# The ALiBi and band mask moves from a VectorE product behind the exponential to an identity matmul ahead of it

## The edit

The mask tile holds logarithms: minus 8 times the ALiBi penalty inside the band, -32768 outside. Ahead of a tile's score matmuls TensorE multiplies the identity with this tile, 128x512 in one matmul, into the score bank; the scores accumulate on it. The exponential (scale 0.125) writes bf16 straight into the buffer that the value product reads. VectorE's product and its semaphore are gone. The value product waits for the exponential, the exponential for the value product ten tiles back. The place of the three f32 buffers now gives six more bf16 ones, and there are ten in all. `LAG` stays 3.

```diff
+NPT = 10
+MASKED = -32768.0
...
-    EXPT = tiles("expt", 3, [128, 512], F32)
     PT = tiles("pt", 4, [128, 512], BF16)
+    PX = sb("px", [128, 6, 512], BF16)
+    EXPT = [PX[:, 2 * i:2 * i + 2, :].rearrange("p a b -> p (a b)").bitcast(F32) for i in range(3)]
+    PBB, TMPB = PT[0:2], PT[2:4]
+    PT = PT + [PX[:, i, :] for i in range(6)]
...
             elif what == "score":                                    # TensorE
+                q.wait_ge(d_mats, 32)
+                q.wait_ge(d_mask, 16)
+                psum_free(q, u.st_old)
+                pe.matmul(PS[3 + u.st][:, :].rearrange("p (a c) -> p a c", c=256), lhsT=identB[:, :],
+                          rhs=BIAS[:, u.hg, :].unsqueeze(1).to_broadcast([128, 2, 256]), start=True, stop=False, skip_group_check=True)
...
-                psum_free(q, u.st_old)
                 q.wait_ge(s_qzero, 2)
                 q.wait_ge(s_q3zero, 2)
                 for ks, kap, qap, c0, w in u.s:
-                    ins = pe.matmul(PS[3 + u.st][:, c0:c0 + w], lhsT=kap, rhs=qap, start=True, stop=True)
+                    ins = pe.matmul(PS[3 + u.st][:, c0:c0 + w], lhsT=kap, rhs=qap, start=False, stop=True, skip_group_check=True)
                 ins.then_inc(s_score, 1)
             elif what == "pv":                                       # TensorE
-                q.wait_ge(s_mask, u.t + 1)
+                q.wait_ge(s_exp, u.t + 1)
...
-                    ins = pe.matmul(o(ub), lhsT=..., rhs=PT[u.t % 4][:, c0:c0 + w],
+                    ins = pe.matmul(o(ub), lhsT=..., rhs=PT[u.t % NPT][:, c0:c0 + w],
...
             elif what == "score":                                    # ScalarE
                 q.wait_ge(s_score, u.t + 1)
-                if u.t >= 3:
-                    q.wait_ge(s_mask, u.t - 2)
-                act.activation(out=EXPT[u.t % 3][:, :], in_=PS[3 + u.st][:, :], func=AF.Exp, scale=0.125).then_inc(s_exp, 1)
+                if u.t >= NPT:
+                    q.wait_ge(s_pv, u.t - NPT + 1)
+                act.activation(out=PT[u.t % NPT][:, :], in_=PS[3 + u.st][:, :], func=AF.Exp, scale=0.125).then_inc(s_exp, 1)
...
-            elif what == "score":                                    # VectorE
-                q.wait_ge(d_mask, 16)
-                q.wait_ge(s_exp, u.t + 1)
-                if u.t >= 4:
-                    q.wait_ge(s_pv, u.t - 3)
-                dve.tensor_tensor(out=PT[u.t % 4][:, :].rearrange("p (a c) -> p a c", c=256), in0=EXPT[u.t % 3][:, :].rearrange("p (a c) -> p a c", c=256),
-                                  in1=MASK[:, u.hg, :].unsqueeze(1).to_broadcast([128, 2, 256]), op=ALU.mult).then_inc(s_mask, 1)
...
-        md = np.where(qq >= kk, np.exp(-m * (qq - kk)), 0.0)
-        mp = np.where(kk >= qq, np.exp(-m * (qq - kk + 128)), 0.0)
+        md = np.where(qq >= kk, -8.0 * m * (qq - kk), MASKED)
+        mp = np.where(kk >= qq, -8.0 * m * (qq - kk + 128), MASKED)
```

More of the change, by code:

```diff
@@ L240, in build_program @@
     ident_d = din("ident", [128, 128]); bones_d = din("bones", [128, 128])
-    masks_d = din("masks", [128, 8 * 256])
+    bias_d = din("bias", [128, 8 * 256])
     dbias_d = din("dbias", [128, 8])
@@ L291, in build_program @@
     xT = sb("xT", [128, 8, SBT], BF16)
-    MASK = sb("mask", [128, 8, 256], BF16)
+    BIAS = sb("biasB", [128, 8, 256], BF16)
     identF = sb("identF", [128, 128], F32); identB = sb("identB", [128, 128], BF16)
@@ L363, in build_program @@
     XR = [LD[0], LD[1], EXPT[2], NL[2]]
-    PBB, TMPB = PT[0:2], PT[2:4]
     NQ = 16 * NS
@@ L385, in build_program @@
     s_ldl, s_ldx, s_skx, s_tanh, s_sexp, s_sact = sem("ldl"), sem("ldx"), sem("skx"), sem("tanh"), sem("sexp"), sem("sact")
-    s_mset, s_pj, s_mask, s_xnorm, s_xput, s_kbd = sem("mset"), sem("pj"), sem("maskd"), sem("xnorm"), sem("xput"), sem("kbd")
+    s_mset, s_pj, s_xnorm, s_xput, s_kbd = sem("mset"), sem("pj"), sem("xnorm"), sem("xput"), sem("kbd")
     s_tta, s_mx1, s_mixd, s_outd, s_sdve = sem("tta"), sem("mx1"), sem("mixd"), sem("outd"), sem("sdve")
@@ L973, in build_program @@
     rPJ, rST, rGT = Ring(3), Ring(3), Ring(2)
-    rSQ, rNL, rEXPT, rPT, rTT, rLD, rAS = Ring(4), Ring(3), Ring(3), Ring(4), Ring(4), Ring(2), Ring(3)
+    rSQ, rNL, rTT, rLD, rAS = Ring(4), Ring(3), Ring(4), Ring(2), Ring(3)
     rKF, rKO, rVO, rSG, rXST, rT2 = Ring(2), Ring(3), Ring(7), Ring(4), Ring(4), Ring(4)
@@ L1210, in tensor_program @@
                             q.wait_ge(s_ldl, old.ln + 1)
-                q.wait_ge(s_mask, u.t + 1)
+                q.wait_ge(s_exp, u.t + 1)
                 ub = PS[UA if u.h == 0 else UB]
                 for i, (vs, vap, c0, w, o) in enumerate(u.v):
-                    ins = pe.matmul(o(ub), lhsT=vap[:, 0:128] if u.h == 0 else vap[:, 64:192], rhs=PT[u.t % 4][:, c0:c0 + w],
+                    ins = pe.matmul(o(ub), lhsT=vap[:, 0:128] if u.h == 0 else vap[:, 64:192], rhs=PT[u.t % NPT][:, c0:c0 + w],
                                     start=u.first and i == 0, stop=False, skip_group_check=True)
@@ L1479, in scalar_program @@
                     if u.sg >= 2:
-                        q.wait_ge(s_mask, NT)
+                        q.wait_ge(s_pv, NT)
                 else:
@@ L1784, in gpsimd_program @@
             elif what == "post" and u.kind == "late":
-                pool.dma_start(out=MASK[:, :, :].rearrange("p a b -> p (a b)"), in_=masks_d).then_inc(d_mask, 16)
+                pool.dma_start(out=BIAS[:, :, :].rearrange("p a b -> p (a b)"), in_=bias_d).then_inc(d_mask, 16)
             elif what == "post" and u.kind == "xp2" and u.dst is not None:
@@ L2043, in make_in_maps @@
         m = dict(x=f(x), xh=f(xh), flag=flag, xs=f(inp["x_sample"][sl, 0]), win=win, gainb=gainb, wba=wba, wbb=wbb, wout=wout,
-                 qkg=qkg, sk=sk, skw=skw, ident=ident, bones=bones, masks=masks, dbias=dbias,
+                 qkg=qkg, sk=sk, skw=skw, ident=ident, bones=bones, bias=masks, dbias=dbias,
                  ca1=f(inp["cache_a1_kv"][0, sl].reshape(NS, 128, 1024)),
```

## The program it belongs to

```python
s = jnp.einsum("nbqgrd,nbkgd->nbgrqk", qb, kk).astype(jnp.float32) * (hd ** -0.5)
delta = np.arange(BLOCK)[:, None] + BLOCK - np.arange(2 * BLOCK)[None, :]
valid = (delta >= 0)[None] & (delta <= max_delta)[None] & (k_abs[:, None, :] >= 0)
bias = -jnp.asarray(slopes).reshape(kh, rep)[:, :, None, None] * (delta * dist).astype(np.float32)
p, lse = masked_softmax(s + bias, valid[:, None, None], sink)
o = jnp.einsum("nbgrqk,nbkgd->nbqgrd", p.astype(v.dtype), vv)
```

## The kernel as it stood

| what | value |
|---|---|
| median of 3 runs | 2214.03 us (2209.53 to 2225.94) |
| the profiled execution's own span, slowest core | 2230.7 us |
| spans of the 8 cores in it | 2198.0 to 2230.7 us |
| TensorE busy | 1770.7 us (79%) |
| VectorE busy | 1298.1 us (58%) |
| ScalarE busy | 1185.6 us (53%) |
| GpSimd busy | 495.8 us (22%) |
| chain that ended last, by engine | PE 50%, DMA 13%, ACT 11%, issue 10%, DVE 8% |

### Its profile

The page is one execution under the profiler, slowest core; times in us unless marked ns, Lnnn a source line. Parts: engine busy times, 40 slices in busy tenths (PEclk is TensorE's granted clock), DMA queues, the critical chain, the costliest instruction groups (busy, mean ns, idle before and its releaser), DMA issues.

```text
span 2230.7 us, 44433 instructions; the slowest of 8 cores (2198.0 to 2230.7 us)
## 1 busy us (share of the span) xinstructions
PE 1770.7 (79%) x14352; PEld 1088.3 (49%) x14352; DVE 1298.1 (58%) x2014; ACT 1185.6 (53%) x2190; POOL 495.8 (22%) x579
## 2 busy tenths in 40 slices
PE   3676767876889868998589885855876999999996
PEld 1454545553656545565365663432442445444442
DVE  3554466555465634655356565864884666766763
ACT  3544565765677746776367774874985111111110
POOL 1132112314123221322313322321222011111111
PEclk8898888988999978999799997997998999999998
DMA  7497845679568995889857696987567477776765
GB/s 178 131 228 211 172 152 145 174 164 188 159 175 173 188 196 144 171 171 183 170 163 183 154 176 159 178 156 154 138 152 161 131 221 226 184 215 202 199 179 147
DMA packets 133135, 387.67 MB, mean 174 GB/s; under 512 B 15392, under 2 KB 87600, under 8 KB 128656
## 3 DMA queue, kind: packets, MB, share of 16 engines
q10 hardware_dynamic: 5680, 178.06, 34.2%
q1 hardware_dynamic: 97024, 119.95, 20.5%
q0 software_dynamic: 30208, 86.82, 18.8%
HBM read 360.08 MB, written 230.06 MB: 265 GB/s over the span
## 4 chain that ended last, share of the span: by engine, by line
PE 50%; DMA 13%; ACT 11%; issue 10%; DVE 8%; SPq 4%; another core or an unknown queue 1%; ACTq 1%; POOL 1%; DVEq 0%; POOLq 0%
PE ps L1155 16%; PE ps L1267 9%; PE ps L1152 6%; PE ps L1286 5%; DMA xT<-scr_x 4%; PE ps L1299 4%; PE ps L1214 3%; PE ps L1194 3%; DMA sa<-ra 2%; DMA rw<-win 2%; SPq L1931 2%; ACT expt L1420 2%; PE ps L1166 2%; SPq L1934 2%; ACT nl L1401 2%
## 5 line engine op out<-in xcount | busy, mean ns | idle before, releaser
L1155 PE MATMUL ps<-xT,rw 128*128 128x512 bf16 x2368 | 632.7, 402 | 71.2 <-DMA xT<-scr_x 54.1
L1596 DVE TENSOR_TENSOR pt<-expt,mask 128x512 bf16<-128x512 f32 x512 | 390.3, 779 | 238.2 <-ACT expt L1420 226.4
L1155 PEld LDWEIGHTS ps<-xT,rw 128*128 128x128 bf16 x2368 | 235.0, 104 | 317.8 <-issue 127.9
L1420 ACT ACTIVATE expt<-ps 128x512 f32<-128x512 f32 x512 | 297.1, 603 | 107.3 <-PE ps L1194 97.5
L1372 ACT ACTIVATE sq<-ps 128x512 bf16<-128x512 f32 x257 | 151.5, 590 | 230.1 <-PE ps L1155 229.1
L1401 ACT ACTIVATE nl<-ps,epsS 128x512 f32<-128x512 f32 x257 | 176.4, 686 | 163.7 <-PE ps L1166 158.8
L1152 PE MATMUL ps<-rw,xT 128*128 128x128 bf16 x3328 | 222.3, 225 | 32.8 <-issue 14.8
L1152 PEld LDWEIGHTS ps<-rw,xT 128*128 128x128 bf16 x3328 | 210.1, 120 | 42.2 <-issue 36.0
L1214 PE MATMUL ps<-pt,rd 128*128 128x128 bf16 (+1 forms) x1280 | 183.2, 274 | 49.6 <-DVE tt L1609 29.0
L1194 PE MATMUL ps<-ra,rd 128*128 128x128 bf16 (+1 forms) x1280 | 153.5, 237 | 67.4 <-DVE ra L1635 36.0
L1820 POOL COPY ra<-sq 64x512 bf16<-64x512 bf16 x64 | 65.7, 1027 | 628.3 <-DVE sq L1556 508.0
(11 more groups left out here) (174 smaller groups left out, 2576.1 us busy)
## 6 DMA issues: line engine op xcount, KB each, us to landing
xT<-scr_x SPq DMA_DIRECT2D x40, 1024.0 KB, 13.2
sa<-ca ACTq DMA_DIRECT2D x32, 1020.0 KB, 10.8
ra<-ca POOLq DMA_DIRECT2D x48, 512.0 KB, 6.8
rw<-win POOLq DMA_DIRECT2D x72, 256.0 KB, 13.6
rb<-x SPq DMA_DIRECT2D x32, 512.0 KB, 7.1
rb<-xh SPq DMA_DIRECT2D x16, 512.0 KB, 9.3
scr_x<-xT POOLq DMA_DIRECT2D x8, 1024.0 KB, 8.7
scr_ab<-ra SPq DMA_DIRECT2D x64, 128.0 KB, 7.1
```

Source lines behind the costliest of these rows:

```text
L1155: ins = pe.matmul(bank[:, 0:u.ncols], lhsT=wt[:, n, :], rhs=rhs, start=(n == 0), stop=(n == 7))
L1420: act.activation(out=EXPT[u.t % 3][:, :], in_=PS[3 + u.st][:, :], func=AF.Exp, scale=0.125).then_inc(s_exp, 1)
L1596: dve.tensor_tensor(out=PT[u.t % 4][:, :].rearrange("p (a c) -> p a c", c=256), in0=EXPT[u.t % 3][:, :].rearrange("p (a c) -> p a c", c=25 ...
```

## A guess before measuring

The prediction took TensorE, the fullest engine in the attention stretch, as the bound: 113 (matmuls) + 8 - 45 (VectorE waits) - 15 (clock) = about +60 us, some 2272 us. It predicted 2270 us, range 2215 to 2318.

## Timing with the edit

Change in run time: +0.67%.

| what | before | after |
|---|---|---|
| median, 16 runs each | 2215.78 us | 2230.67 us |
| ratio of the times, 95% interval | | 1.0067 (1.0044 to 1.0090), about +15 us (+10 to +20) |
| span of the profiled execution, slowest core | 2230.7 us | 2219.6 us |
| TensorE / VectorE / ScalarE busy | 1770.7 / 1298.1 / 1185.6 us | 1848.5 / 929.9 / 1187.8 us |

The kernel is a little slower. The ratio leaves out executions in which the cores of one die ran at a lower clock; the medians don't. Two single profiled executions can't show 15 us (cores of one of them lie 22 to 33 us apart); here the later one is even the shorter. The traces serve to show where the time of each engine went, and the interval says what it came to.

What follows compares the result with a forecast made beforehand.

Steps and rivals of the forecast that it cites:

- its two largest terms: Attention stretch: 113 us added on TensorE for 512 matmuls, and 45 us given back from TensorE's waits that VectorE ended.
- The step that failed: TensorE, attention stretch: work stands in one order, so added work moves everything behind it; 512 matmuls at 0.22 us, 113 us.
- The DMA waits: TensorE, attention stretch: waits for DMA (54.1 us for xT) stay, or shrink a little as the work stretches.
- The waits that VectorE ends: TensorE, attention stretch: about 94 us of waits for product, copies and norm products; half given back, 45 us.
- the loss can't be much below 15 us: Whole kernel: the change can't come much below +15 us unless nearly every VectorE wait goes.
- The way to a faster kernel that it named: All 94 us of waits end, clock 0.91 to 0.96 gives 55 us back: about 2180 us; faster by over 1% 0.11.
- The clock term: Attention stretch: fewer gaps raise the granted clock a little, another 10 to 20 us back on TensorE's 1052.79; 15 in the sum.
- The sum's further 8 us: An added 8 us in the sum 113 + 8 - 45 - 15, which the prediction doesn't explain.
- near 130 us: Attention stretch: cost of the 512 added matmuls on TensorE where the clock is at its lower level, instead of 113 us.
- What bore out: TensorE, chain of waits: one 128x512 matmul takes 0.22 us, and six in a row 1.33 us.

## Afterwards

### Why the prediction was wrong

The forecast was +56 us (2270 against 2214) and the measurement +15 us (+10 to +20). The direction was right: work moves from VectorE, which isn't full, to TensorE, which is the fullest engine, and the kernel gets slower. The size was nearly four times too large. The measured 2230.67 us lies in the stated range of 2215 to 2318, but an outcome within 1% had been given a chance of 0.17 only, and the sum behind the forecast doesn't hold in its two largest terms.

**The step that failed.** The prediction said of TensorE's order of work: "whatever is added to it moves everything behind it", and so charged 512 matmuls at 0.22 us, 113 us, less 15 for the clock. With the identity matmul added to the kernel before and VectorE's product kept, the time rose by 21 us only (ratio 1.0094, 1.0061 to 1.0127). The time is small for this reason: TensorE was idle 453 of 2217 us, most of it in the attention stage, in waits for an answer from another engine to something that TensorE itself had handed over a few matmuls earlier. Such a wait ends at a moment that the other engine sets. A matmul put in ahead of it mostly fills the wait and moves little. In the trace with the matmul alone, TensorE's busy time rose by 91 us and its idle time fell by 82, in all kinds of waits: those ended by VectorE from 254 to 215 us though VectorE's work was the same, by ScalarE from 89 to 74, by DMA from 83 to 65. (These are means over six cores of single executions, whose spans lie 9 us apart where the timed runs give 21, so the split is good to some 10 us.)

**Shown by putting the same work elsewhere.** 512 matmuls of the same shape among gates, merge and output projection, where TensorE is 90% busy (522.86 of 581 us before), cost 89 us (79 to 99), with idle time down by 23 only. So the matmul isn't cheap in itself. Nor is the clock the reason: its mean rose from 0.921 to 0.930 in both places. A second set of 512 among the attention tiles cost about 46 us (28 to 64) on top of the kernel after, with idle time down by 40. The price of a matmul here is what the waits around it leave over.

**The DMA waits.** The prediction kept the DMA waits as they were, "or shrink a little". They shrank from 83 to 69 us in the kernel after, and to 65 with the matmul alone. With the bulk cache copies cut to one row each the kernel was 149 us faster and its DMA waits were 6 us; the matmul, added to that, cost 36 us (about 21 to 52) rather than 21 (14 to 28). So most of the 113 us is absorbed without any DMA to wait for. That DMA waits take up a smaller part is likely from the traces, and the times don't show it.

**The waits that VectorE ends.** The prediction gave back 45 us, half of the 94 us of such waits that it listed (it left out one line with 36.0 us and one with 13.6 between 300 and 1650 us, which in the kernel after still had 34.6 and 19.7 on the same core). With neither product nor matmul the time fell by 12 us (4 to 20): waits ended by VectorE fell by 34 us, but those ended by ScalarE rose by 20 and by DMA by 11. The chain of a norm (projection, square, sum, logarithm, exponential, product) goes over ScalarE three times, and a TensorE that is no longer held by VectorE waits for ScalarE's square instead (31.8 us in 34 waits, from 21.5 in 24). This term was too large by a factor of nearly four as well, and its error hid part of the first one. The two halves measured apart give 21 - 12 = 9 us; together they measured 15, and the intervals overlap. VectorE's occupied queue accounts for some 25 us of such waits, whether or not its work is on the path: with a product of about the same length (789 ns on average, 779 before) put back beside the path, where TensorE never waits for it, the waits ended by VectorE were 212 us again, against 215 with the matmul added and the product still on the path, and 188 in the kernel after, without a product. How the 12 us divide between the queue and the shorter way from exponential to value product stays open: that run was timed too coarsely (+8 to +50 us over the kernel before).

The prediction also held that the loss can't be much below 15 us unless nearly every wait that VectorE ends goes. It came out at 15 with 188 of 254 us of them still there, because the matmul's own price was so much lower. The way to a faster kernel that it named, all 94 us back and the clock at 0.96, didn't come about: the clock reached 0.93.

**The clock term** was about right: 10 to 20 us were forecast. The projection's 2368 matmuls, which nothing changed, took 616.4 us of busy time after and 632.7 before on the slowest cores, 16 us less, and 13 us less on the mean of the six cores whose matmuls are all on record, with the granted clock at 0.93 against 0.91 in the attention stretch. Part of this can be that fewer matmuls end in a gap, with their end counted whole. Over all 1765 us of TensorE's work the rise of the mean clock from 0.921 to 0.931 comes to 19 us, an estimate from these three numbers. That the added work raises the clock shows in all pairs (0.921 to 0.930 with the matmul alone, 0.942 with it twice). The sum's further 8 us, presumably for stretches at the lower level, have no row behind them, and neither has the "near 130 us" for the matmuls at that level: at the mean clock of 0.91 the 113 us would be 124, and wholly at the lower level some 220, as one such matmul then takes 0.43 us from start to start (see the last section).

**What bore out.** One 128x512 matmul takes 0.22 us in a row of them. The Trainium skill, TensorE: Matmul & The Clock Gate (Wait — 56ns, not 53.3ns?), has 215.7 ns from start to start for back-to-back matmuls of 512 columns at the upper clock. This trace agrees: six in a row took 1.33 us. The new matmul's mean duration of 391 ns is not its price; consecutive ones overlap.

**How the page could have told.** The rows already showed that the fullest engine wasn't a full one: between 300 and 1650 us TensorE was idle 297 of 1350 us. Some 83 us of that were 72 waits of 1.1 us on average for VectorE's and ScalarE's pieces of norms and tiles, and 54 us were four waits for the DMA of xT. The Trainium skill, Perfetto Trace Analysis (Identifying the Most-Contended Engine), warns that matmul busy time is no good measure of how near TensorE is to its limit and names the share of weight loads among the better ones. Here that share was 49% before and 51% after, beside 79% and 83% of matmul busy time; which of the two is the nearer to the limit no run here shows.

### What to carry to other kernels

Work added to an in-order engine costs only what its waits can't take up, even on the fullest engine. Before pricing it, ask of the waits around the new instruction when they end: if another engine's progress or a DMA sets that, the added time is subtracted from the wait, and half or more of it can vanish; where the engine is 90% busy, charge it nearly in full (89 of 113 us here, against 21 among the tiles). In the same way, removing work that ends a wait pays only until the next thing that isn't ready: 390 us of VectorE work were worth 12 us. Adding one half of a change alone, and taking out the other half alone, is what showed two wrong terms that partly cancelled in the sum: 106 us charged for the matmul, net of the clock, against 21 measured, and 45 given back for the freed VectorE against 12.

### What the runs showed that was not expected

- Slack is used up step by step: 512 matmuls more cost 21 us (14 to 28) beside VectorE's product and 27 (17 to 36) without it, the next 512 about 46 (28 to 64), the same 512 in the last stage 89 (79 to 99). TensorE's idle time fell by 82, 82, 40 and 23 us.
- More TensorE work raised the granted clock: 0.921, 0.930 and 0.942 with none, one and two added matmuls a tile. After a stop the lower level can be read directly. The trace with the matmul alone, core 3 from 1004 to 1011 us (start, duration; idle time before it in brackets):

```profile
1004.22 0.38 PE L1181 MATMUL ps<-mask,identB 128*128 128x512 bf16 x1
1004.43 0.41 PE L1198 MATMUL ps<-ra,rc 128*128 128x128 bf16 x4
1006.91 0.58 PE L1218 MATMUL ps<-pt,rc 128*128 128x128 bf16 x4 [2.07 <-issue]
1007.29 0.63 PE L1181 MATMUL ps<-mask,identB 128*128 128x512 bf16 x1
1007.72 0.63 PE L1198 MATMUL ps<-ra,rc 128*128 128x128 bf16 x4
...
1011.11 0.41 PE L1198 MATMUL ps<-ra,rc 128*128 128x128 bf16 x4
```

  Behind an idle time of 2.07 us one 128x512 matmul lasts 0.63 us where it took 0.38, and four score matmuls 0.63 where they took 0.41. From the start of the identity matmul to the next it is 0.43 us instead of 0.21: the lower of the two levels (1.2 against 2.4 GHz). The granted clock was 0.50 from 1006.90 to 1008.50 us, and 1.00 from 1010 to 1012, where the durations are back.
- The bulk cache copies, which no engine computes on, are worth 6.7% of the kernel: 2072.5 us with one row of each against 2225, with TensorE's DMA waits down from 83 to 6 us. No other single thing tried moved the time as much.
